# One hybrid decoder layer on one NeuronCore: queries and keys of the dilated attention turned by DMA instead of by TensorE

## The chip, the cores and the metric

The kernel runs on one core of a Trainium2 chip. The metric is the device time of one execution in microseconds (us); less is better. An execution has five engines that run side by side and meet at semaphores: TensorE (PE in the profile, its weight loads PEld), VectorE (DVE), ScalarE (ACT), GpSimd (POOL) and SyncE (SP), which here only issues DMAs.

## The reference

The layer works on 256 tokens (2 halves of 128) with a model width of 2048, all in float32. This is the part that the change touches, the dilated attention with three groups of 8 heads of 128:

```python
h = rmsnorm(x, g_mix[i])
proj = h @ w_in[i]
...
dqkv = proj[..., OFF_DIL:OFF_GATE].reshape(B, S, N_DIL_GROUPS, 3, N_HEADS_DIL, DIL_HEAD)
for g, (win, dil) in enumerate(DIL_GROUPS):
    qg = rmsnorm(dqkv[:, :, g, 0], g_q_dil[i, g])
    kg = rmsnorm(dqkv[:, :, g, 1], g_k_dil[i, g])
    vg = dqkv[:, :, g, 2]
    qg = jnp.concatenate([rope(qg[..., :DIL_ROT], positions), qg[..., DIL_ROT:]], axis=-1) * scale_dil
    kg = jnp.concatenate([rope(kg[..., :DIL_ROT], positions), kg[..., DIL_ROT:]], axis=-1)
    o, m, l = dilated_window_attention(qg, kg, vg, dil, win // dil)
...
o_dil = jnp.einsum('gbsh,gbshc->bshc', wgt.astype(x.dtype), jnp.stack(outs, axis=0))
merged = gates[:, :, 0] * (o_mla @ w_br_mla[i]) + gates[:, :, 1] * (o_dil @ w_br_dil[i])
x = x + merged @ w_o[i]
```

Around it stand two feed-forward blocks (before and after), a latent attention with its own projections, the branch gates and a last gated projection.

## The kernel before

**Units.** Nearly all work is matrix products with float32 weights. SP loads a weight tile of 128 x 1024 (512 KB) into one of 4 slots of `raw`. ScalarE rounds it into `wh` (the high part, line 953), VectorE subtracts to get `wl` (the low part, line 1390), and TensorE multiplies: xh by wh, xh by wl, xl by wh, for two token halves and two banks of 512 columns, 12 products of 128 x 512. That is a unit. One semaphore each (`raw_in`, `hi_ready`, `lo_ready`, `unit_done`) ties the four engines, and each engine has its order written out by hand. `ahead(n, k)` splits the tile of unit n + 4 as soon as TensorE is through unit n; SP loads the tile of unit n + 8 as soon as the tile of unit n + 4 is split, because that frees its slot of `raw`.

**Passes.** Queries and keys of the three groups are six passes of 16 units: q of group 0, k of group 0, q of group 1 and so on, numbered s = 0 to 5. The passes write PSUM banks 0 to 3 and 4 to 7 in turn. Pass 0 runs interleaved with the latent attention. While TensorE runs pass s + 1, the result of pass s is worked up: `evict` (ScalarE, lines 1258 to 1265) copies it to `tok` with the norm's scale and squares it back into its banks; `follow` on VectorE sums the squares at step k = 0, takes the inverse root, applies it with the gains (line 1823) and rotates the first 32 columns of each head (lines 1623 to 1628) for token half 0 at k = 3 and 4 and for half 1 at k = 5 and 6, which raises `dil_ready`. At k = 11 `qk_pass` on TensorE turns the 8 heads of both halves with 16 transposes of 128 x 128 into the same banks (line 813), and `follow` on ScalarE copies them in two halves of 128 x 1024 to `qT` or `kT` (line 1275). After pass 5 comes one more pass, the values of group 2 (`U_V2`), under which pass 5 is worked up. Before its unit 15 TensorE computes the first scores of the dilated attention (`first_scores`, line 663), VectorE masks them at k = 14 (line 1643), and the attention follows, interleaved with gate units.

**A transpose by DMA that is already there.** The feed-forward blocks turn their activations another way. ScalarE takes a float32 tile apart into a plane of the low and one of the high 16 bits (`halves_apart`, lines 1063 and 1064), SP issues two DMA transposes, one for each token half of 128 x 1024 16-bit numbers (line 372), and ScalarE puts the planes together in float32 places (`halves_together`, lines 1069 and 1070).

Of the kernel before, what the change touches and what calls it, by code (L numbers as in the profile page):

```python
# [6 lines left out]
ACT = mybir.ActivationFunctionType  # L7
# [5 lines left out]
U16 = mybir.dt.uint16  # L13
ds = bass.ds
# [36 lines left out]
def hybrid_layer(nc, out, x, p, positions, g_ffn1, w1_gate, w1_up, w1_down, g_mix, w_in, g_cq, w_uq,  # L51
# [39 lines left out]
    with ExitStack() as ctx:  # L91
        def sem(name):
            return ctx.enter_context(nc.semaphore(name))
# [7 lines left out]
        def banks(b, width):  # L101

            return flat[:, b * BANK:b * BANK + width]
# [45 lines left out]
        for q in range(len(DOWN_PAIRS)):  # L149
# [28 lines left out]
        vd = at("vd", 64 * KB, [P, GROUPS, T * UNIT])  # L178
        tok = at("tok", 88 * KB, [P, T, UNIT])
        ropeA, ropeB = (at(n, 96 * KB + 512 * j, [P, H, ROT // 2]) for j, n in enumerate(("ropeA", "ropeB")))  # L180
# [44 lines left out]
        dil_tok, dil_sq, dil_ss, dil_var, dil_dev, dil_ready, dil_turned, dil_T, dil_v = (  # L225
            sem(n) for n in ("dil_tok", "dil_sq", "dil_ss", "dil_var", "dil_dev", "dil_ready", "dil_turned",
# [90 lines left out]
        def _(sp):  # L317
# [72 lines left out]
            def projection(u0, c0):  # L390
                for k in range(KD):
                    wide(u0 + k, k, w_in, k, c0)
# [16 lines left out]
            with sp.Fori(0, GROUPS - 1) as g:  # L409
                projection(U_QK + KD + g * (2 * KD), K_COLS + g * (3 * UNIT))  # L410
                projection(U_QK + 2 * KD + g * (2 * KD), Q_COLS + 3 * UNIT + g * (3 * UNIT))
            projection(U_QK + (2 * GROUPS - 1) * KD, K_COLS + (GROUPS - 1) * 3 * UNIT)
            projection(U_V2, V_COLS + (GROUPS - 1) * 3 * UNIT)
            j = 0
            for w, c0, K in ((w_in, OFF_GATE, KD), (w_in, OFF_GATE + D, KD), (w_br_mla, 0, H), (w_br_dil, 0, H)):
                for k in range(0, K, 2):
                    square(U_MERGE + j, j, w, k, c0)
                    j += 1
# [32 lines left out]
        @block.gpsimd  # L451
        def _(pool):
            for s in (a_ready, res_ready, dil_turned, dil_T, dil_ready, m_ready, mprod_ready):
                pool.sem_inc(s, PRIMED)
            pool.memset(ones[:, :], 1.0).then_inc(ones_ready, 1)
# [3 lines left out]
        def _(pe):  # L459
# [344 lines left out]
            def qk_pass(s, a, u0, at_last=None):  # L804
                for k in range(KD):
                    if k == KD - 1 and at_last:
                        at_last()
                    if k == 11:
                        pe.wait_ge(dil_ready, PRIMED + 2 * s)
                        for h in range(H):  # L810
                            for t in range(T):
                                c0 = (4 - 4 * a) * BANK + h * S + t * P
                                mm = pe.transpose(flat[:, c0:c0 + P], tok[:, t, h * HD:(h + 1) * HD], ident[:, :])  # L813
                        mm.then_inc(dil_turned, 1)
                    wide_unit(u0 + k, k, k, hTh, hTl, 4 * a, UNIT, KD)

            pe.wait_ge(o_lo, len(items))
            with pe.Fori(0, GROUPS - 1) as g:
                pe.wait_ge(dil_T, PRIMED + 4 * g)
                qk_pass(2 * g + 1, 1, U_QK + KD + g * (2 * KD))  # L820
                pe.wait_ge(dil_T, PRIMED + 4 * g + 2)
                qk_pass(2 * g + 2, 0, U_QK + 2 * KD + g * (2 * KD))
            last = 2 * GROUPS - 1
            pe.wait_ge(dil_T, PRIMED + 2 * last - 2)
            qk_pass(last, 1, U_QK + last * KD)
# [9 lines left out]
            def first_scores():  # L835
                pe.wait_ge(dil_T, PRIMED + 4 * GROUPS)
                score(len(items), 0, dil_scores, 4)

            pe.wait_ge(dil_T, PRIMED + 2 * last)
            qk_pass(last + 1, 0, U_V2, first_scores)  # L840
# [99 lines left out]
        def _(act):  # L940
# [339 lines left out]
            with act.Fori(0, GROUPS - 1) as g:  # L1280
# [744 lines left out]
```

## Time and profile before

| | |
|---|---|
| median of 3 runs | 2408.36 us (2407.91 to 2410.57) |
| the profiled execution | 2407.3 us, its span 2405.5 us |
| PE busy | 2393.3 us (99%) |
| DVE busy | 1838.9 us (76%) |
| ACT busy | 1390.4 us (58%) |
| DMA | 467.05 MB, mean 194 GB/s |
| stage of passes 1 to 5 and the values pass | about 938 to 1212 us |

The page gives busy time and instruction counts of each engine, the span in 40 slices, the chain of work that ended last, and groups of instructions. The trace behind it answers closer questions: a timeline of an engine in a window, the instructions that touch one tile, the time from a DMA's issue to its landing.

### The profile page before, as it was taken

To read this page: it belongs to the slowest core of one execution; us is meant where nothing else is said; L and a number is where in the kernel's file an instruction comes from. 1 tells how busy PE (TensorE), PEld (TensorE's weight loads), DVE (VectorE), ACT (ScalarE), POOL (GpSimd) and SP (SyncE) were. 2 spreads that over 40 slices of the span, in tenths; PEclk is the share of its full clock that TensorE was granted. 3 is DMA by queue.
4 is the path that set the end of the run, shared out by engine and by line. 5 is a ranking of instruction groups with operands and counts; after the bars stand their busy time and mean duration, and the time that the engine had idled before them with its cause. 6 is when DMAs were issued, how large, how long until landed. Compare 5 with 4: busy or idle time off the path is not lost.

```text
span 2405.5 us, 28712 instructions
## 1 busy us (share of the span) xinstructions
PE 2393.3 (99%) x10921; PEld 1983.5 (82%) x10921; DVE 1838.9 (76%) x2233; ACT 1390.4 (58%) x1680; POOL 0.4 (0%) x5
## 2 busy tenths in 40 slices
PE   9999999999999999999999999999999999999999
PEld 7888888878888877888888888888888888788887
DVE  6889899797986666657656788558888987896855
ACT  6666666664555665454455555356666666655553
POOL 0000000000000000000000000000000000000000
PEclk9999999999999999999999999999999999999999
DMA  7776767656656654666634666567676767565664
GB/s 244 208 232 193 236 201 224 203 176 212 202 182 193 183 155 135 193 183 183 192 115 131 201 195 198 190 182 209 199 224 205 216 214 219 171 213 193 206 194 165
DMA packets 231284, 467.05 MB, mean 194 GB/s; under 512 B 52649, under 2 KB 54641, under 8 KB 231153
## 3 DMA queue, kind: packets, MB, share of 16 engines
q1 hardware_dynamic: 230704, 464.96, 63.2%
q8 instruction: 83, 1.36, 0.2%
q14 instruction: 49, 0.39, 0.0%
q10 hardware_dynamic: 448, 0.34, 0.0%
HBM read 453.70 MB, written 2.10 MB: 189 GB/s over the span
## 4 chain that ended last, share of the span: by engine, by line
PE 96%; DVE 3%; ACT 0%; issue 0%; DMA 0%; SPq 0%; ACTq 0%
PE ps L467 38%; PE ps L487 12%; PE ps L489 12%; PE ps L488 12%; PE ps L589 6%; PE ps L591 6%; PE ps L590 6%; PE ps L663 1%; PE ps L679 1%; DVE wl L1390 1%; PE ps L505 1%; PE ps L690 1%; PE ps L813 0%; DVE TL_d L1501 0%; PE ps L497 0%
## 5 line engine op out<-in xcount | busy, mean ns | idle before, releaser
L1390 DVE TENSOR_TENSOR wl<-raw,wh 128x1024 fp32r<-128x1024 f32 x773 | 934.3, 1221 | 462.8 <-ACT wh L953 458.1
L953 ACT ACTIVATE wh<-raw 128x1024 fp32r<-128x1024 f32 x773 | 810.2, 1056 | 688.2 <-PE ps L467 387.3
L487 PE MATMUL ps<-wh,hT 128*128 128x512 f32 x1160 | 453.9, 391 | 2.0 <-DVE hT L1410 1.3
L489 PE MATMUL ps<-wh,hT 128*128 128x512 f32 x1160 | 451.5, 389 | 0.0
L488 PE MATMUL ps<-wl,hT 128*128 128x512 f32 x1160 | 451.4, 389 | 0.0
L467 PE MATMUL ps<-wh,hT 128*128 128x512 f32 (+1 forms) x1536 | 415.0, 388 | 1.2 <-DVE om L1659 1.0
L467 PEld LDWEIGHTS ps<-wh,hT 128*128 128x128 f32 x1536 | 283.5, 188 | 57.5 <-issue 1.2
L487 PEld LDWEIGHTS ps<-wh,hT 128*128 128x128 f32 x1160 | 217.8, 188 | 47.1 <-DVE hT L1410 1.6
L489 PEld LDWEIGHTS ps<-wh,hT 128*128 128x128 f32 x1160 | 217.8, 188 | 45.6
L488 PEld LDWEIGHTS ps<-wl,hT 128*128 128x128 f32 x1160 | 217.9, 188 | 44.4
L467 PE MATMUL ps<-wl,hT 128*128 128x512 f32 (+1 forms) x768 | 234.6, 387 | 0.0
L1052 ACT ACTIVATE TH<-sums 128x1024 fp32r<-128x1024 f32 x108 | 114.7, 1062 | 110.5 <-DVE sums L1493 89.2
L467 PEld LDWEIGHTS ps<-wl,hT 128*128 128x128 f32 x768 | 142.9, 188 | 29.2
L467 PE MATMUL ps<-wh,aTh 128*128 128x512 f32 x480 | 148.1, 390 | 0.0
L467 PE MATMUL ps<-wh,aTl 128*128 128x512 f32 x480 | 147.8, 389 | 0.0
L467 PE MATMUL ps<-wl,aTh 128*128 128x512 f32 x480 | 147.8, 389 | 0.0
L1501 DVE TENSOR_TENSOR TL<-sums,TH 128x1024 fp32r<-128x1024 f32 x108 | 127.0, 1217 | 0.0
L467 PEld LDWEIGHTS ps<-wh,aTl 128*128 128x128 f32 x480 | 90.1, 188 | 18.7
L467 PEld LDWEIGHTS ps<-wl,aTh 128*128 128x128 f32 x480 | 90.1, 188 | 18.7
L467 PEld LDWEIGHTS ps<-wh,aTh 128*128 128x128 f32 x480 | 89.8, 188 | 18.5
L1052 ACT ACTIVATE TH_d<-sums_d 128x1024 fp32r<-128x1024 f32 x56 | 59.5, 1062 | 57.7 <-DVE sums_d L1493 46.2
L1045 ACT ACTIVATE wh<-raw 128x512 fp32r<-128x512 f32 x91 | 57.4, 631 | 45.6 <-PE ps L489 24.9
(318 smaller groups left out, 3099.5 us busy)
## 6 DMA issues: line engine op xcount, KB each, us to landing
raw<-in_w_in SPq DMA_DIRECT2D x208, 512.0 KB, 3.7
raw<-in_w_gate SPq DMA_DIRECT2D x176, 512.0 KB, 4.0
raw<-in_w_up SPq DMA_DIRECT2D x176, 512.0 KB, 4.6
raw<-in_w_down SPq DMA_DIRECT2D x176, 512.0 KB, 4.5
raw<-in_w_o SPq DMA_DIRECT2D x32, 512.0 KB, 4.4
raw<-in_w_ple_gate SPq DMA_DIRECT2D x32, 512.0 KB, 4.4
raw<-in_w_br_mla SPq DMA_DIRECT2D x16, 512.0 KB, 4.0
raw<-in_w_br_dil SPq DMA_DIRECT2D x16, 512.0 KB, 4.2
```

The source lines that it names most:

```text
L467: mm = pe.matmul(ps[:, b0 + 2 * t + m, 0:e - c], a, w[:, s, c:e], start=first, stop=last)
L487: pe.matmul(ps[:, b0 + t, :], xh, wh[:, s, c], start=first, stop=False)
L488: pe.matmul(ps[:, b0 + t, :], xh, wl[:, s, c], start=False, stop=False)
L489: mm = pe.matmul(ps[:, b0 + t, :], xl, wh[:, s, c], start=False, stop=last)
L589: pe.matmul(ps[:, bank, :], xh, yh, start=start, stop=False)
L590: pe.matmul(ps[:, bank, :], xh, yl, start=False, stop=False)
L591: return pe.matmul(ps[:, bank, :], xl, yh, start=False, stop=stop)
L953: act.activation(wh[:, j % SLOTS, :], raw[:, j % SLOTS, :], ACT.Copy).then_inc(hi_ready, 1)
L1045: act.activation(wh[:, s, BANK:UNIT], raw[:, s, BANK:UNIT], ACT.Copy).then_inc(hi_ready, 1)
L1052: act.activation(dst[:, 2 * a:2 * a + 2, :], src[:, 2 * a:2 * a + 2, :], ACT.Copy).then_inc(TH_ready, 1)
L1390: dve.tensor_tensor(wl[:, j % SLOTS, :], raw[:, j % SLOTS, :], wh[:, j % SLOTS, :].bitcast(F32), ALU.subtract).then_inc(lo_ready, 1)
L1501: dve.tensor_tensor(dst[:, 2 * a:2 * a + 2, :], src[:, 2 * a:2 * a + 2, :], hi[:, 2 * a:2 * a + 2, :].bitcast(F32), ALU.subtract).then_inc ...
```

## The change

The 96 transposes on TensorE go. ScalarE takes each token half of `tok` apart into two planes of 16 bits (`heads_apart`), SP issues one DMA transpose of 128 x 2048 16-bit numbers for each half (`turn_heads`), and ScalarE puts the planes together in `qT` or `kT` (`heads_together`). The loops over groups on ScalarE and SP are unrolled; on TensorE and VectorE they stay. `tok_T[t]` lies on the place of `tok[:, t]`. `evict` now waits for `dil_T` and TensorE for `dil_ready` at the start of a pass.

```diff
-            def projection(u0, c0):
+            def turn_heads(s, t):
+
+                sp.wait_ge(tok_apart, 2 * s + t + 1)
+                sp.dma_start_transpose(tok_T[t][:, :, :, :].rearrange("p b h s -> p (b h) s"),
+                                       planes_t[:, :, :].rearrange("p b c -> p (b c)")).then_inc(tok_in, 16)
+
+            def projection(u0, c0, after=-1):
+
                 for k in range(KD):
+                    if k == 2 and after >= 1:
+                        turn_heads(after - 1, 1)
+                    if k == KD - 2 and after >= 0:
+                        turn_heads(after, 0)
                     wide(u0 + k, k, w_in, k, c0)
...
+                    if j == 1:
+                        turn_heads(2 * GROUPS - 1, 1)
                     square(U_MERGE + j, j, w, k, c0)
...
-            def qk_pass(s, a, u0, at_last=None):
+            def qk_pass(a, u0, at_last=None):
                 for k in range(KD):
                     if k == KD - 1 and at_last:
                         at_last()
-                    if k == 11:
-                        pe.wait_ge(dil_ready, PRIMED + 2 * s)
-                        for h in range(H):
-                            for t in range(T):
-                                c0 = (4 - 4 * a) * BANK + h * S + t * P
-                                mm = pe.transpose(flat[:, c0:c0 + P], tok[:, t, h * HD:(h + 1) * HD], ident[:, :])
-                        mm.then_inc(dil_turned, 1)
                     wide_unit(u0 + k, k, k, hTh, hTl, 4 * a, UNIT, KD)
...
             def first_scores():
                 pe.wait_ge(dil_T, PRIMED + 4 * GROUPS)
+                pe.wait_ge(dil_ready, PRIMED + 4 * GROUPS)
                 score(len(items), 0, dil_scores, 4)
...
-                act.wait_ge(dil_turned, PRIMED + s)
+                act.wait_ge(dil_T, PRIMED + 2 * s)
...
-                if k == 11:
-                    act.wait_ge(dil_turned, PRIMED + s + 1)
-                    for e in range(2):
-                        heads = slice(e * H // 2, (e + 1) * H // 2)
-                        act.activation((qT, kT)[a][:, heads, ds(g, 1), :].rearrange("p h a s -> p h (a s)"),
-                                       banks(4 * a + 2 * e, UNIT).rearrange("p (h s) -> p h s", s=S), ACT.Copy)\
-                           .then_inc(dil_T, 1)
+                if k == 6:
+                    heads_apart(s, 0)
+                if k == 9:
+                    heads_together(s, a, g, 0)
+                if k == (9 if s == 2 * GROUPS - 1 else 10):
+                    heads_apart(s, 1)
+                if k == (12 if s == 2 * GROUPS - 1 else 13):
+                    heads_together(s, a, g, 1)
+
+            def heads_apart(s, t):
+
+                act.wait_ge(dil_ready, PRIMED + 2 * s + t + 1)
+                for b in range(2):
+                    ins = act.activation(planes_t[:, b, :], tok_16[:, t, :, b], ACT.Copy)
+                ins.then_inc(tok_apart, 1)
+
+            def heads_together(s, a, g, t):
+
+                act.wait_ge(tok_in, 16 * (2 * s + t + 1))
+                for b in range(2):
+                    dst = (qT_16, kT_16)[a][:, :, ds(g, 1), t * P:(t + 1) * P, b].rearrange("p h a s -> p h (a s)")
+                    ins = act.activation(dst, tok_T[t][:, b, :, :], ACT.Copy)
+                ins.then_inc(dil_T, 1)
```

On ScalarE, in the values pass under which pass 5 is worked up, these rows stood between the splits of steps k = 9 and k = 13 (`kT<-ps` is the copy of turned keys out of PSUM):

```order
L953 ACTIVATE wh<-raw 128x1024 [waits unit_done,raw_in1]
L953 ACTIVATE wh<-raw 128x1024 [waits unit_done,raw_in2]
L953 ACTIVATE wh<-raw 128x1024 [waits unit_done,raw_in3]
L1275 ACTIVATE kT<-ps 128x4x256 [waits dil_turned]
L1275 ACTIVATE kT<-ps 128x4x256
L953 ACTIVATE wh<-raw 128x1024 [waits unit_done,raw_in0]
L953 ACTIVATE wh<-raw 128x1024 [waits unit_done,raw_in1]
```

The same steps in the changed kernel; `tok_T_122` and `tok_T_123` are the turned planes of token halves 0 and 1, `planes_t` the planes before the DMA:

```order
L962 ACTIVATE wh<-raw 128x1024 [waits unit_done,raw_in1]
L1301 ACTIVATE kT<-tok_T_122 128x8x128 [waits tok_in]
L1301 ACTIVATE kT<-tok_T_122 128x8x128
L1293 ACTIVATE planes_t<-tok 128x1024 [waits dil_ready]
L1293 ACTIVATE planes_t<-tok 128x1024
L962 ACTIVATE wh<-raw 128x1024 [waits unit_done,raw_in2]
L962 ACTIVATE wh<-raw 128x1024 [waits unit_done,raw_in3]
L962 ACTIVATE wh<-raw 128x1024 [waits unit_done,raw_in0]
L1301 ACTIVATE kT<-tok_T_123 128x8x128 [waits tok_in]
L1301 ACTIVATE kT<-tok_T_123 128x8x128
L962 ACTIVATE wh<-raw 128x1024 [waits unit_done,raw_in1]
```

Half 0 is put together and half 1 taken apart at k = 9, where nothing stood; half 1 is put together at k = 12, one step after the place of the old copies, and behind a wait for a DMA.

SP's queue from the end of its loop over groups (line 409) to the merge stage, before:

```order
L320 REGISTER_ALU
L409 REGISTER_ALU
L409 COMPARE_AND_BRANCH
L321 DMA raw<-in_w_in 128x1024 [waits lo_ready] x32
L328 DMA raw<-in_w_in 128x2x512 [waits lo_ready] x16
```

The same stretch now, without the loop. The tiles of 128 x 1024 are those of passes 4 and 5 and of the values pass, the tiles of 128 x 2 x 512 those of the merge stage:

```order
L397 DMA_TRANSPOSE tok_T_122<-planes_t 128x16x128 [waits tok_apart]
L325 DMA raw<-in_w_in 128x1024 [waits lo_ready] x4
L397 DMA_TRANSPOSE tok_T_123<-planes_t 128x16x128 [waits tok_apart]
L325 DMA raw<-in_w_in 128x1024 [waits lo_ready] x12
L397 DMA_TRANSPOSE tok_T_122<-planes_t 128x16x128 [waits tok_apart]
L325 DMA raw<-in_w_in 128x1024 [waits lo_ready] x2
L332 DMA raw<-in_w_in 128x2x512 [waits lo_ready]
L397 DMA_TRANSPOSE tok_T_123<-planes_t 128x16x128 [waits tok_apart]
L332 DMA raw<-in_w_in 128x2x512 [waits lo_ready] x15
```

Weight tiles stood alone in this queue; now 4 and 12 of them alternate between one transpose and the next, and these are the last four of the twelve. Every weight tile behind a transpose now also waits until ScalarE has taken that half apart and SP has issued the transpose.

## Rows read from the trace of the kernel before

**Rows 1.** The page: busy us, share of span, instructions; then the chain by engine.

```profile
PE 2393.3 (99%) x10921; PEld 1983.5 (82%) x10921; DVE 1838.9 (76%) x2233; ACT 1390.4 (58%) x1680; POOL 0.4 (0%) x5
...
PE 96%; DVE 3%; ACT 0%; issue 0%; DMA 0%; SPq 0%; ACTq 0%
```

**Rows 2.** Windows: stretch, length, each engine's busy us (count), clock, DMA share, GB/s.

```profile
938.00:1209.00 271.00, 269.99 (x1242) 224.90 (x1242) 174.62 (x307) 139.69 (x142) 0.00 (x0) 1.00 0.62 184
939.90:985.20 45.30, 45.30 (x208) 37.73 (x209) 29.27 (x51) 24.42 (x25) 0.00 (x0) 1.00 0.60 180
```

**Rows 3.** Tile tok, PE: durations min/median/max in ns, first and last start.

```profile
L813 PE MATMUL ps<-ident,tok x96: 270/272/273, 970.0 to 1198.1; 128*128 128x128 f32 x96
```

**Rows 4.** Timeline of PE (start, us, instruction) around the first and last batch.

```profile
969.97 1.91 PE L813 MATMUL ps<-ident,tok 128*128 128x128 f32 x16
971.63 0.71 PE L467 MATMUL ps<-wh,hT 128*128 128x512 f32 x2
...
1196.42 1.91 PE L813 MATMUL ps<-ident,tok 128*128 128x128 f32 x16
1198.08 0.71 PE L467 MATMUL ps<-wh,hT 128*128 128x512 f32 x2
```

**Rows 5.** Timeline of ACT, pass 1 and the start of pass 2.

```profile
959.28 1.06 ACT L953 ACTIVATE wh<-raw 128x1024 fp32r<-128x1024 f32 x1 [1.65 <-PE ps L467]
...
967.44 1.06 ACT L953 ACTIVATE wh<-raw 128x1024 fp32r<-128x1024 f32 x1 [1.66 <-PE ps L467]
970.17 1.06 ACT L953 ACTIVATE wh<-raw 128x1024 fp32r<-128x1024 f32 x1 [1.67 <-PE ps L467]
...
986.57 2.10 ACT L1261 ACTIVATE tok<-ps,small 128x1024 f32<-128x1024 f32 x2
```

**Rows 6.** Timeline of DVE: end of half 0's rotation, splits of pass 2.

```profile
959.62 0.28 DVE L1628 TENSOR_TENSOR tok<-tok,ropeB 128x128 f32<-128x128 f32 x1
...
995.10 2.35 DVE L1390 TENSOR_TENSOR wl<-raw,wh 128x1024 fp32r<-128x1024 f32 x2
```

**Rows 7.** Timeline of ACT in the first feed-forward block: planes apart, planes together.

```profile
70.81 1.04 ACT L1063 ACTIVATE planes<-gs 128x1024 uint16<-128x1024 uint16 x1
...
72.70 1.99 ACT L953 ACTIVATE wh<-raw 128x1024 fp32r<-128x1024 f32 x2
...
93.29 1.35 ACT L1069 ACTIVATE aR<-planes_T 128x1024 uint16<-128x1024 uint16 x1
...
95.71 1.04 ACT L953 ACTIVATE wh<-raw 128x1024 fp32r<-128x1024 f32 x1
```

**Rows 8.** Tile planes_T, windows around pairs at 117 and 73 us: issue ns, landing us.

```profile
L372 SPq DMA_TRANSPOSE planes_T<-planes x2: 1245/1782/2318, 117.5 to 118.8; - x2
DMA to landing us min/median/max: 4.4/4.5/4.7
...
L372 SPq DMA_TRANSPOSE planes_T<-planes x2: 1358/2304/3250, 73.3 to 74.7; - x2
DMA to landing us min/median/max: 5.3/5.6/5.9
```

**Rows 9.** Tile raw, 940 to 1200 us: time to landing of 512 KB tiles.

```profile
DMA to landing us min/median/max: 3.3/3.6/6.3
```

**Rows 10.** Timeline of ACT, DVE and PE, end of the values pass.

```profile
1193.95 1.06 ACT L953 ACTIVATE wh<-raw 128x1024 fp32r<-128x1024 f32 x1 [1.66 <-PE ps L467]
...
1209.06 0.83 PE L663 MATMUL ps<-kT,qT 128*128 128x128 f32 x6
1209.32 1.06 ACT L953 ACTIVATE wh<-raw 128x1024 fp32r<-128x1024 f32 x1 [1.66 <-PE ps L467]
...
1210.41 1.23 DVE L1390 TENSOR_TENSOR wl<-raw,wh 128x1024 fp32r<-128x1024 f32 x1 [1.49 <-ACT wh L953]
...
1211.56 0.55 DVE L1643 CUSTOM_DVE_ANT_1 prob_d<-ps,m_dil 128x384 f32<-128x384 f32 x1
...
1214.94 0.50 PE L487 MATMUL ps<-wh,hT 128*128 128x512 f32 x1 [0.65 <-DVE vd L1632]
```

More of the change, by code:

```diff
@@ L178, in hybrid_layer @@
         vd = at("vd", 64 * KB, [P, GROUPS, T * UNIT])
+        qT_16, kT_16 = (a[:, :, :, :].bitcast(U16).rearrange("p h g (s b) -> p h g s b", b=2) for a in (qT, kT))
         tok = at("tok", 88 * KB, [P, T, UNIT])
+        tok_16 = tok[:, :, :].bitcast(U16).rearrange("p t (c b) -> p t c b", b=2)
+        planes_t = at("planes_t", 97 * KB, [P, 2, UNIT], U16)
+        tok_T = [at(f"tok_T{t}", (88 + 4 * t) * KB, [P, 2, H, P], U16) for t in range(T)]
         ropeA, ropeB = (at(n, 96 * KB + 512 * j, [P, H, ROT // 2]) for j, n in enumerate(("ropeA", "ropeB")))
@@ L224, in hybrid_layer @@
                              "mla_turned", "rT_q", "rT_k", "nT_even", "nT_odd"))
-        dil_tok, dil_sq, dil_ss, dil_var, dil_dev, dil_ready, dil_turned, dil_T, dil_v = (
-            sem(n) for n in ("dil_tok", "dil_sq", "dil_ss", "dil_var", "dil_dev", "dil_ready", "dil_turned",
+        dil_tok, dil_sq, dil_ss, dil_var, dil_dev, dil_ready, tok_apart, tok_in, dil_T, dil_v = (
+            sem(n) for n in ("dil_tok", "dil_sq", "dil_ss", "dil_var", "dil_dev", "dil_ready", "tok_apart", "tok_in",
                              "dil_T", "dil_v"))
@@ L408, in _ @@
             projection(U_QK, Q_COLS)
[L409 to L413, printed above, removed]
+            for s in range(1, 2 * GROUPS):
+                projection(U_QK + s * KD, (Q_COLS, K_COLS)[s % 2] + s // 2 * (3 * UNIT), s - 1)
+            projection(U_V2, V_COLS + (GROUPS - 1) * 3 * UNIT, 2 * GROUPS - 1)
             j = 0
@@ L452, in _ @@
         def _(pool):
-            for s in (a_ready, res_ready, dil_turned, dil_T, dil_ready, m_ready, mprod_ready):
+            for s in (a_ready, res_ready, dil_T, dil_ready, m_ready, mprod_ready):
                 pool.sem_inc(s, PRIMED)
@@ L818, in _ @@
             with pe.Fori(0, GROUPS - 1) as g:
[L819 to L822, printed above, removed]
+                pe.wait_ge(dil_ready, PRIMED + 4 * g)
+                qk_pass(1, U_QK + KD + g * (2 * KD))
+                pe.wait_ge(dil_ready, PRIMED + 4 * g + 2)
+                qk_pass(0, U_QK + 2 * KD + g * (2 * KD))
             last = 2 * GROUPS - 1
-            pe.wait_ge(dil_T, PRIMED + 2 * last - 2)
-            qk_pass(last, 1, U_QK + last * KD)
+            pe.wait_ge(dil_ready, PRIMED + 2 * last - 2)
+            qk_pass(1, U_QK + last * KD)
             def dil_scores(h, t):
@@ L836, in first_scores @@
                 pe.wait_ge(dil_T, PRIMED + 4 * GROUPS)
+                pe.wait_ge(dil_ready, PRIMED + 4 * GROUPS)
                 score(len(items), 0, dil_scores, 4)
-            pe.wait_ge(dil_T, PRIMED + 2 * last)
-            qk_pass(last + 1, 0, U_V2, first_scores)
+            pe.wait_ge(dil_ready, PRIMED + 2 * last)
+            qk_pass(0, U_V2, first_scores)
             def first_gates(u):
@@ L1270, in follow @@
                     root(dvar, ddev, dil_var, s + 1, dil_dev)
-                if k == 11:
-                    act.wait_ge(dil_turned, PRIMED + s + 1)
-                    for e in range(2):
-                        heads = slice(e * H // 2, (e + 1) * H // 2)
-                        act.activation((qT, kT)[a][:, heads, ds(g, 1), :].rearrange("p h a s -> p h (a s)"),
-                                       banks(4 * a + 2 * e, UNIT).rearrange("p (h s) -> p h s", s=S), ACT.Copy)\
-                           .then_inc(dil_T, 1)
+                if k == 6:
[17 more added lines that the diff above has]
+                ins.then_inc(dil_T, 1)
             evict(0, 0)
-            with act.Fori(0, GROUPS - 1) as g:
+            for g in range(GROUPS - 1):
                 for k in range(KD):
```

## The prediction, made before the changed kernel ran

> **What bounds the kernel now.** I read the page first: PE is busy for 99% of the span, and 96% of the chain that ended last is PE [rows 1]. So an engine other than PE matters only where it makes PE wait, and what leaves PE's queue shortens the time unless something steps in. Then I read the windows of the stage that the change touches: over 271 us of passes 1 to 5 and most of the values pass PE is busy for all but 1.0 us, its clock is granted in full, and in pass 1 alone PE works 45.30 of 45.30 us while DVE works 29.3 and ACT 24.4 [rows 2]. The timelines of PE, ACT and DVE then show how close the other engines run behind.
>
> **What the change removes from PE.** 96 transposes [rows 3], in six batches of 16. A single one shows 272 ns, but they overlap, so I take the distance between starts: the batch starts at 969.97 and the next product at 971.63, which is 1.66 us; the last batch gives 1198.08 - 1196.42 = 1.66 us again [rows 4]. The products behind keep their pace. 6 x 1.66 = 9.96 us, all on PE and so on the path. The ceiling of the gain is 10.0 us.
>
> **What it adds on ACT.** Each token half needs two activations to take it apart and two to put it together. The same operations on the same 128 x 1024 shapes are in the feed-forward block: apart 72.70 - 70.81 = 1.9 us for two, together 95.71 - 93.29 = 2.4 us for two [rows 7]. A pass gets 2 x (1.9 + 2.4) = 8.6 us and loses its two copies out of PSUM, which I put at 1.9 us by the activations of that shape in the same rows. ACT goes from 24.4 to about 31 us of a pass that becomes 43.6 us long, so it fits on average. What hides it is the ring of four slots: a unit's tile is split three units of PE work ahead, at (45.30 - 1.66) / 16 = 2.73 us a unit. Unrolling the loop on ACT also takes out some table loads that the loop's start makes necessary; they lie beside PE's work, and I count them at nothing.
>
> **What it adds on SP and the DMA queue.** This has no row of its own: the transpose is of 2048 columns, and those in the trace are of 1024. The nearest rows are pairs of them, which move the same bytes in the same number of blocks. From the first issue to the last landing a pair takes about 118.8 + 4.4 - 117.5 = 5.7 us at the least and 74.7 + 5.9 - 73.3 = 7.3 us at the most, and SP is busy issuing for 1.25 + 2.32 = 3.6 us and 1.36 + 3.25 = 4.6 us [rows 8]. Call the time from issue to landing L. Below 5.7 it may come, since one instruction replaces two and no weight tile was issued right ahead of the second half's transpose; I let it go down to 4.4, one half alone. I take 6.0 for half 0, behind whose issue a tile is still landing, and 5.7 for half 1.
>
> Now the schedule of pass 1, which is the same as before up to here. Half 0 is rotated at 959.90 [rows 6]. ACT's split of k = 6 starts at 959.28 [rows 5] and is followed after 0.97 us by the planes: 960.25 to 962.15. SP issues at 962.2, the planes land at 968.2. The split of k = 9 starts at 967.44 [rows 5] and leaves ACT free at 968.4, so half 0 is put together at 968.4 to 970.8 without a wait. The split of k = 10, before at 970.17 [rows 5], comes at 970.8, half 1 is taken apart at 971.8 to 973.7 and lands at 979.4; its place in the queue, behind the split of k = 13 (three units after 970.17, at about 978.3), begins at 979.3. It ends at 981.8, in time for the last two splits. Queued behind these waits on ACT are the splits of two to four units, and for each of them PE still has about 2.5 us in hand at the closest place (below).
>
> Behind the transposes on SP stand weight tiles. The worst three are those that SP would issue between 973.3 and 978 and now issues from 973.7 + 3.6 = 977.3 on. A tile lands in 3.6 us at the median and 6.3 at the most [rows 9], and the first is split after 981.8. Three in a row come in close to their splits but not behind PE's need, which is another three units off. I count the queue at nothing; were that cover gone, each microsecond of late tile beyond it would be one on PE.
>
> Against the change speaks a rule of the Trainium skill, "Vector Engine: DVE Perf Modes", section "The three transpose paths": it gives the DMA crossbar 1309 ns for one 128 x 128 block of 16-bit numbers against 390 ns on TensorE, and its rules for kernel authors prefer TensorE. An estimate from that page is 16 blocks x 1.3 = 21 us for L. The trace has 16 blocks in 5.7 to 7.3 us, so it does not bear that out for many blocks in one command; the sum stays with the rows.
>
> **Where something is late: the last boundary.** Under the values pass the steps stand closer. In the time of the changed kernel without the last batch (which falls after k = 10), the split of k = 9 is at 1193.95 [rows 10] and half 0 is put together at 1194.9 to 1197.3, half 1 taken apart until 1199.2. With L = 5.7 it lands at 1204.9 and is put together until 1207.3. PE wants its first scores at 1209.06 - 1.66 = 1207.4 [rows 10]: just in time. But the split of k = 13 and of k = 14 now start at 1207.3 and 1208.3. Before, VectorE's split started 1.09 us after ACT's last one (1210.41 - 1209.32) and the mask 1.15 us later at 1211.56 [rows 10]. Now that is 1208.3 + 1.09 + 1.15 = 1210.55, against 1211.56 - 1.66 = 1209.9 had all moved up by the gain. This mask, its exponential and the copy of the values are what PE waits for at 1214.94 [rows 10]. So 0.65 us of the gain is lost here; with L = 7.3 it is 2.25 us, with L at 5.0 or less nothing.
>
> **The sum.** 9.96 - 0.65 = 9.3 us. From the profiled execution's 2407.3 us that gives 2398.0 us. The median of the runs is 1.06 us above it, so 2408.36 - 9.3 = **2399.1 us**.
>
> **Rivals.**
>
> A: the last boundary costs more, and the passes a little. With L = 7.3 everywhere the boundary takes 2.25 us. Work out when a pass stalls: half 1 is issued at 962.2 + L + 2.4 + 1.0 + 1.9 and together at 969.9 + 2L; two more splits put `evict` at 971.9 + 2L. Without delay it would be at 986.57 - 1.66 = 984.9 [rows 5]. The slack behind it: the second split of the next pass's tiles ends at 995.10 + 1.2 = 996.3 [rows 6], and PE, which began that pass at 985.2 (the end of pass 1 in [rows 2]), needs it five units on at 998.8, so 2.5 us. A pass stalls by 2L - 15.5 us, from L = 7.75. For 7.3 none does; for 8.0 it is 0.5 us in each of five passes and 3 us at the boundary, a gain of 4.5 us: 2403.9 us. For it speaks that a large command could fill the ring where two small ones didn't (the second of a pair already takes 2.3 us to issue where the first takes 1.2 [rows 8]); against it, that the weights leave the DMA engines 38% free here [rows 2].
>
> B, on the other side: the transpose of 2048 columns takes far longer than the pair, and its landing becomes the bound in each pass. The gain is gone where five passes stall by 2 us each, at L = 8.75; above that the kernel is slower. With twice the slowest pair, L = 14.6, it would be 5 x 13.7 = 69 us of stalls less 10: about 2467 us. Only a nonlinear cost of the command speaks for it. The skill's 21 us would put it further still.
>
> C: the gain is not there because something else already paces PE beside the transposes. Then the time would stay near 2408. Against it: PE shows no idle time in pass 1 [rows 2], and DVE would have 29.3 us of work in 43.6 us.
>
> **Numbers.** The forecast has 0.75 (2397.6 to 2401.5), A 0.14, B 0.06, C 0.05. A measurement of this kernel can tell about 0.2% (4.8 us) from no change. Faster by more than that takes a time under 2403.5: forecast and most of A, 0.86. Within it: C, the rest of A and a narrow part of B, 0.08. Slower: 0.06. The range goes from 2397.6, the full 10.0 us and 0.8 us of spread, to 2404.5, just past the case of L = 8.0.
>
> **What would show it.** Right: PE's busy time about 10 us lower, no `tok` transposes, a pass of about 43.6 us with PE at 100%; ACT's planes at 1.04 and 1.35 us an instruction; the new transposes landing 5 to 7 us after issue; ACT hardly waiting before it puts planes together, save in the values pass; a distance from PE's first scores to the first gate product up to 1 us longer than before. Wrong: landings over 7.75 us, weight products that wait for `wl` at the start of a pass, or ACT waiting for `raw` behind a transpose.

## The result and the profile after

The changed kernel takes 2396.22 us (median of 4 runs, 2395.95 to 2397.99) against 2408.15 us (4 runs, 2407.91 to 2410.57) of the kernel before: a ratio of 0.9951, 95% interval 0.9939 to 0.9964, a gain of 11.9 us. Forecast were 2399.1 us and a range from 2397.6 to 2404.5. The sign was right; the gain is larger than forecast and the time lies below the range.

The page of the changed kernel (busy us, share of span, instructions; the chain by engine; then the group of planes taken apart and the first of the two that put them together: busy us, mean ns | idle before):

```profile
PE 2383.5 (99%) x10825; PEld 1973.5 (82%) x10825; DVE 1839.6 (77%) x2233; ACT 1424.1 (59%) x1713; POOL 0.4 (0%) x5
...
PE 96%; DVE 3%; ACT 0%; issue 0%; DMA 0%; SPq 0%; ACTq 0%
...
L1293 ACT ACTIVATE planes_t<-tok 128x1024 uint16<-128x1024 uint16 x24 | 23.9, 1041 | 0.0
...
L1301 ACT ACTIVATE qT<-tok_T 128x1024 uint16<-128x1024 uint16 x12 | 15.4, 1347 | 0.2 <-DMA tok_T<-planes_t 0.2
```

PE has exactly 96 instructions fewer and is busy 9.8 us less [rows 1]; it is still 96% of the chain. The planes cost 1.04 and 1.35 us an instruction, as the same shapes did [rows 7]. In the third group the number behind the bar is how long ACT waited for turned planes: 0.2 us, once.

The windows below run from the start of pass 1 to PE's first scores, in the kernel before and then in the changed one (stretch, length, busy us and count of PE, PEld, DVE, ACT and POOL, granted clock, DMA share, GB/s):

```profile
939.90:1209.00 269.10, 269.10 (x1236) 224.27 (x1237) 174.27 (x305) 138.71 (x141) 0.00 (x0) 1.00 0.62 185
```

```profile
942.00:1200.50 258.50, 258.50 (x1140) 214.12 (x1141) 173.91 (x305) 173.93 (x174) 0.00 (x0) 1.00 0.74 215
```

PE is busy in all of both. The stage is 10.6 us shorter, between the starts themselves too (1209.06 - 939.90 = 269.16 us and 1200.50 - 941.97 = 258.53 us), though ACT does 35 us more in it and the DMA share rises from 0.62 to 0.74. A pass takes 43.5 us from one `evict` to the next (986.84 to 1030.36), as forecast (43.6).

The new transposes on SP's queue (duration of the issue in ns min/median/max, first and last start), and their landing:

```profile
L397 SPq DMA_TRANSPOSE tok_T<-planes_t x12: 1564/1631/2931, 964.4 to 1192.6; - x12
...
DMA to landing us min/median/max: 3.6/3.7/6.5
```

This is the number that the prediction lacked: L is 3.7 us at the median, not 5.7 to 6.0. ACT's timeline shows what follows, in pass 1 and at the end of the values pass:

```profile
970.52 2.56 ACT L1301 ACTIVATE qT<-tok_T 128x1024 uint16<-128x1024 uint16 x2
...
973.89 1.99 ACT L1293 ACTIVATE planes_t<-tok 128x1024 uint16<-128x1024 uint16 x2
...
981.40 2.56 ACT L1301 ACTIVATE qT<-tok_T 128x1024 uint16<-128x1024 uint16 x2
...
986.84 2.10 ACT L1270 ACTIVATE tok<-ps,small 128x1024 f32<-128x1024 f32 x2
...
1190.55 1.98 ACT L1293 ACTIVATE planes_t<-tok 128x1024 uint16<-128x1024 uint16 x2
...
1196.29 2.56 ACT L1301 ACTIVATE kT<-tok_T 128x1024 uint16<-128x1024 uint16 x2
```

`evict` starts at 986.84; pass 1 began 2.07 us later than before (see below), so on the old scale that is 984.77, where 984.9 was the undelayed time. In the values pass half 1 is taken apart by 1192.5, lands at about 1196.3 and is together at 1198.85, 1.65 us before PE's first scores. PE and VectorE there:

```profile
1200.50 0.83 PE L678 MATMUL ps<-kT,qT 128*128 128x128 f32 x6
...
1202.99 0.55 DVE L1668 CUSTOM_DVE_ANT_1 prob_d<-ps,m_dil 128x384 f32<-128x384 f32 x1
...
1206.38 0.49 PE L502 MATMUL ps<-wh,hT 128*128 128x512 f32 x1 [0.64 <-DVE vd L1657]
```

From the scores to the mask it is 2.49 us and to the gate product 5.88 us; before it was 2.50 and 5.88 [rows 10]. The last boundary costs nothing.

### The profile page after: what moved, and what is told of

It is laid out like the page before. It is cut to its first block, busy times and chain, and to the rows that moved or that the text cites. A ratio compares the mean times of both kernels' runs of the same rounds, so it can differ in the third digit from the quotient of the medians.

```text
span 2396.2 us, 28325 instructions
## 1 busy us (share of the span) xinstructions
PE 2383.5 (99%) x10825; PEld 1973.5 (82%) x10825; DVE 1839.6 (77%) x2233; ACT 1424.1 (59%) x1713; POOL 0.4 (0%) x5
## 4 chain that ended last, share of the span: by engine, by line
PE 96%; DVE 3%; ACT 0%; issue 0%; DMA 0%; SPq 0%; ACTq 0%
PE ps L482 38%; PE ps L502 12%; PE ps L504 12%; PE ps L503 12%; PE ps L604 6%; PE ps L606 6%; PE ps L605 6%; PE ps L678 1%; PE ps L694 1%; DVE wl L1415 1%; PE ps L520 1%; PE ps L705 1%; DVE TL_d L1526 0%; PE ps L512 0%; ACT wh L962 0%
```

## The experiments

The runs were compared by three distances in their profiles, beside their times: the start of pass 1 to the first scores (the stage of the change), the first scores to the first product of `w_o` (attention and merge), and from there to the first sigmoid of the last projection (the feed-forward block behind).

| kernel | median us (runs) | ratio, 95% interval | stage | scores to w_o | w_o to end block |
|---|---|---|---|---|---|
| before | 2408.15 (4) | | 269.2 | 302.0 | 838.5 |
| change | 2396.22 (4) | 0.9951, 0.9939 to 0.9964 | 258.5 | 302.1 | 837.7 |
| change, measured again | 2399.75 (5) | 0.9962, 0.9949 to 0.9976 | 258.5 | 302.0 | 838.6 |
| change, a third time | 2397.60 (5) | 0.9953, 0.9940 to 0.9967 | 258.5 | 302.0 | 837.7 |
| 16 transposes back on PE | 2408.50 (11) | 1.0000, 0.9991 to 1.0009 | 269.2 | 302.0 | 838.4 |
| before, nothing turned | 2398.99 (5) | 0.9961, 0.9947 to 0.9974 | 258.5 | 302.0 | 839.0 |
| before, loops unrolled | 2408.33 (11) | 1.0002, 0.9993 to 1.0011 | 269.1 | 302.0 | 837.7 |
| two transposes a half | 2395.92 (1) | | 258.5 | 302.0 | 837.8 |
| last pass like the others | 2396.81 (1) | | 259.6 | 301.5 | 837.9 |
| each half turned twice | 2420.56 (1) | | 279.9 | 302.8 | 837.7 |
| each half turned three times | 2467.97 (1) | | 326.6 | 303.4 | 837.6 |
| transposes spread as pairs | 2461.52 (2) | 1.0220, 1.0202 to 1.0239 | 324.8 | 302.0 | 837.7 |
| merge blocks by DMA too | 2399.33 (5) | 0.9961, 0.9947 to 0.9974 | 258.5 | 303.4 | 837.7 |

Where only one or two runs stand, the time alone decides little; those rows are read by their stage.

**Is it PE's queue?** The changed kernel with 16 transposes of the identity put back into each pass at k = 11, into the banks and behind the wait of the old ones; nothing reads them. All of the new work on ACT and SP stays.

```diff
+                    if k == 11:
+                        pe.wait_ge(dil_ready, PRIMED + 2 * s)
+                        for h in range(H):
+                            for t in range(T):
+                                c0 = (4 - 4 * a) * BANK + h * S + t * P
+                                pe.transpose(flat[:, c0:c0 + P], ident[:, :], ident[:, :])
                     wide_unit(u0 + k, k, k, hTh, hTl, 4 * a, UNIT, KD)
```

> The changed kernel with 16 transposes of the identity block put back on TensorE at k = 11 of each pass, in the old place and number; their results are not used. If the gain is nothing but TensorE's queue, the time goes back to that of the kernel before, within 1 us, and the stage from pass 1 to the first scores is 269.2 us again. If the gain also comes from ACT and SP (loops unrolled, table loads gone, no copies out of PSUM), it stays 1 to 2 us under the kernel before.

Its stage, as a window in the same columns:

```profile
939.80:1209.00 269.20, 269.17 (x1236) 224.29 (x1237) 173.98 (x305) 174.55 (x174) 0.00 (x0) 1.00 0.73 208
```

The time is that of the kernel before (ratio 1.0000, and the stage within 0.1 us), though ACT (174.6 us) and the DMA (0.73) have the load of the changed kernel (173.9 us, 0.74). So the new work costs nothing beside PE, and the gain in the stage is what left PE's queue.

The other half of that: the kernel before without its transposes. ACT copies what stands in PSUM, so that queries and keys of the dilated attention are not computed; all else runs.

```diff
-                    if k == 11:
-                        pe.wait_ge(dil_ready, PRIMED + 2 * s)
-                        for h in range(H):
-                            for t in range(T):
-                                c0 = (4 - 4 * a) * BANK + h * S + t * P
-                                mm = pe.transpose(flat[:, c0:c0 + P], tok[:, t, h * HD:(h + 1) * HD], ident[:, :])
-                        mm.then_inc(dil_turned, 1)
...
-                act.wait_ge(dil_turned, PRIMED + s)
+                act.wait_ge(dil_T, PRIMED + 2 * s)
```

> The kernel before without its 96 transposes on TensorE; ScalarE copies whatever is in PSUM, so queries and keys of the dilated attention are wrong. Theory 1, a batch costs TensorE 1.66 us and another 0.10 us in the two products behind it: 6 x 1.76 = 10.6 us faster than before. Theory 2, the prediction's 1.66 us alone: 10.0 us. Theory 3, the 11.9 us of the medians come with the transposes: 11.9 us.

```profile
941.70:1200.20 258.50, 258.50 (x1140) 214.07 (x1141) 174.32 (x305) 138.72 (x141) 0.00 (x0) 1.00 0.64 192
```

The stage is that of the changed kernel, to a few hundredths (1200.22 - 941.70 = 258.52 us against 258.53). Turning by DMA comes as cheap as not turning at all, so none of the ceiling was lost, and the ceiling is 10.6 us, not 9.96. That is the first of the three theories; the medians differ by 9.1 us (2408.12 - 2398.99), within the scatter shown below.

**Where the other 0.7 us of the ceiling are.** The timeline of PE in the kernel before, the rows behind those of [rows 4]:

```profile
972.18 0.62 PE L467 MATMUL ps<-wl,hT 128*128 128x512 f32 x2
972.64 1.08 PE L467 MATMUL ps<-wh,hT 128*128 128x512 f32 x4
```

A pair of products starts 0.46 us after the one ahead of it (972.64 - 972.18). The pair right behind the batch takes 972.18 - 971.63 = 0.55 us. So a batch costs 1.66 + 0.10 = 1.76 us, and six are 10.5 to 10.6 us.

**Is it the unrolled loops?** The kernel before with the loops of ACT and SP over the groups unrolled, and nothing else.

```diff
-            with sp.Fori(0, GROUPS - 1) as g:
+            for g in range(GROUPS - 1):
...
-            with act.Fori(0, GROUPS - 1) as g:
+            for g in range(GROUPS - 1):
```

> The kernel before with ScalarE's and SP's loops over groups unrolled, nothing else. If the gain beyond the transposes comes from that (three table loads less on ScalarE, other code), it is 1.3 us faster. If these engines are covered there, no difference within 0.5 us; I expect none.

```profile
941.60:1210.80 269.20, 269.15 (x1237) 224.34 (x1238) 174.47 (x305) 135.10 (x138) 0.00 (x0) 1.00 0.62 185
```

Ratio 1.0002. ACT is busy 3.6 us less than before and has three instructions fewer (table loads), the stage is the same (269.14 us between the starts): the loops' cost lay beside PE, as the prediction had it.

**How much of 11.9 us is the change?** The stage explains 10.6. The changed kernel was measured twice more.

> The changed kernel once more, to narrow the difference. Theory 1 (TensorE's 10.6 us alone) expects 10.6 us within 0.5 us; if the medians stay 11.9 us apart, something else of about 1.3 us is in the change. Executions whose first products run at half clock, as in the first profile, should stand about 2 us above the others.

> The changed kernel again, beside the kernel before on the same chip. The traces say 10.7 us for the stage in each of their pairs; the two comparisons so far say 11.9 and 8.4 us in the medians. If these differ only by which executions began at half clock (about 2 us) and by about 1 us of other short losses, this comparison gives 10.7 us within 1.5.

The differences of medians were 8.4 and 11.0 us, with the same stage of 258.5 us. The first of the two lies outside what its expectation allowed (10.6 us within 0.5), and in the other direction than the 11.9. All 14 runs of the change lie between 2395.9 and 2400.4 us, with a median of about 2398.1; the 35 runs of the kernel before, in the four comparisons, have a median of 2408.3, which is 10.2 us more. So 11.9 us is 10.6 us and a scatter of some 2 us of single executions. The profiles show three sources. One is PE's first products; the first 3 us of them as windows, in the kernel before:

```profile
8.90:12.00 3.10, 3.10 (x14) 2.51 (x15) 1.86 (x3) 0.52 (x1) 0.00 (x0) 1.00 1.04 399
```

and in the changed one, from its third product on:

```profile
9.89:13.20 3.31, 3.31 (x9) 2.58 (x8) 1.29 (x2) 0.00 (x0) 0.00 (x0) 0.51 1.03 387
```

In the profiled execution of before the clock is granted in full and 14 products run in 3.1 us; in that of after it is 0.51, the lower of its two levels (1.2 of 2.4 GHz), and there are 9. The first turning of `c_tok`, which comes before anything that the change touches, starts at 764.8 us in the one and at 766.9 in the other. It is no property of the change: that milestone lies at 764.7 to 765.0 us in the profiles of the kernels with 16 transposes back, with two transposes a half, with the last pass like the others and with the pairs, and at 766.5 to 767.5 us in the other profiles, those of the change among them and that of the kernel before with its loops unrolled. In all of the late ones but one, the first products take 0.63 us each instead of 0.40. The exception is the change measured again (766.5 us), and it shows the second source: its first products run at full pace, start 0.7 us later (9.57 against 8.90), and from 512.9 to 516.3 us the clock is granted at 0.50, with 10 products in that stretch. The expectation that slow first products alone set such executions apart was too simple.

The third source is about 1 us in the feed-forward block behind, 837.6 to 839.0 us whichever the kernel. In the three profiles with 838.4 to 838.6 us the clock is at its lower level for a stretch there; in the kernel before it is 0.50 from 2102.2 to 2105.6 us, with 10 products where the changed kernel has 17 (2093.8 to 2097.2, clock 1.00). The same wait of 1.4 us of PE stands ahead of that place in both, so these traces don't say why one execution falls and another doesn't. The profile with 839.0 us has no such stretch; its loss stays unexplained. The profiled executions of before and after differ by 9.3 us in their spans, and their parts add up: -10.6 in the stage, +2.1 ahead of it, -0.8 in the block behind.

**Why did the pair land more slowly?** Each transpose of 2048 columns is issued as two of 1024, one a plane.

```diff
-                sp.dma_start_transpose(tok_T[t][:, :, :, :].rearrange("p b h s -> p (b h) s"),
-                                       planes_t[:, :, :].rearrange("p b c -> p (b c)")).then_inc(tok_in, 16)
+                for b in range(2):
+                    sp.dma_start_transpose(tok_T[t][:, b, :, :], planes_t[:, b, :]).then_inc(tok_in, 16)
```

> The changed kernel with each transpose of 2048 columns issued as two of 1024, one for each plane. Theory 1: the prediction missed the landing (3.7 us instead of 5.7) because a pair is slower than one command, the second of the pair being held while it is issued; then the second takes about 2.3 us to issue, the pair lands 5 to 6 us after the first issue, and the last boundary costs up to 0.65 us. Theory 2: the pairs of the feed-forward block were slow because of the weight traffic around them; then the pair lands in about 4 us here too and nothing moves. Stage from pass 1 to the first scores: 258.5 us in both; from the scores to the first gate product 5.9 us or up to 6.5.

```profile
L398 SPq DMA_TRANSPOSE tok_T<-planes_t x24: 1231/1238/1837, 962.3 to 1191.7; - x24
...
DMA to landing us min/median/max: 2.7/2.8/5.3
```

From the first issue to the second landing a pair takes 1.24 + 2.8 = 4.0 us, against 3.7 us of one command. Pairing is not what made it 5.7 to 7.3 us in the feed-forward block [rows 8]: a half of the same size lands in 2.8 us here and took 4.4 to 5.9 there, and its issue took up to 3.25 us there against 1.84 here. What differs is what is moving beside it: over the two pairs of [rows 8] (73.3 to 80.6 and 117.5 to 123.2 us) the DMA share is 1.11 and 1.04, over the two transposes of pass 1 in the changed kernel (964.3 to 968.1 and 975.7 to 979.5 us) 0.91 and 0.80. Weight tiles in flight are the likely cause, which this run doesn't isolate.

**How near was the last boundary?** The values pass takes half 1 apart at k = 9 and puts it together at k = 12, one step ahead of the other passes. Here it is like the others, and SP issues the last transpose one tile later to match.

```diff
-                    if j == 1:
+                    if j == 2:
                         turn_heads(2 * GROUPS - 1, 1)
...
-                if k == (9 if s == 2 * GROUPS - 1 else 10):
+                if k == 10:
                     heads_apart(s, 1)
-                if k == (12 if s == 2 * GROUPS - 1 else 13):
+                if k == 13:
                     heads_together(s, a, g, 1)
```

> The changed kernel with the steps of the values pass as in the other passes: half 1 apart at k = 10 and together at k = 13. By the prediction's schedule with the measured 3.7 us, half 1 is together at 1208.05 on the clock where the scores are wanted at 1207.4: 0.6 to 0.8 us later scores (stage 259.2 us) and a total of 0.4 to 0.8 us more. If ScalarE's place at the last boundary doesn't matter, 258.5 us.

Timelines of PE and ACT in it:

```profile
1197.08 2.54 ACT L1301 ACTIVATE kT<-tok_T 128x1024 uint16<-128x1024 uint16 x2
...
1199.66 0.94 PE L678 MATMUL ps<-kT,qT 128*128 128x128 f32 x6 [0.93 <-ACT kT L1301]
```

PE's first scores now wait 0.93 us for ACT, and the stage is 1.1 us longer (1199.66 - 940.04 = 259.62 us); 0.5 of it comes back behind, so 0.6 us in all. The boundary that the prediction named is a real one, and the earlier steps of the changed kernel are what keeps it clear at L = 3.7.

**What would a slow landing have cost?** Each half is turned twice or three times, the next only when the one ahead has landed.

```diff
-                sp.dma_start_transpose(tok_T[t][:, :, :, :].rearrange("p b h s -> p (b h) s"),
-                                       planes_t[:, :, :].rearrange("p b c -> p (b c)")).then_inc(tok_in, 16)
+                for r in range(2):
+                    if r:
+                        sp.wait_ge(tok_in, 16 * (2 * (2 * s + t) + r))
+                    sp.dma_start_transpose(tok_T[t][:, :, :, :].rearrange("p b h s -> p (b h) s"),
+                                           planes_t[:, :, :].rearrange("p b c -> p (b c)")).then_inc(tok_in, 16)
...
-                act.wait_ge(tok_in, 16 * (2 * s + t + 1))
+                act.wait_ge(tok_in, 32 * (2 * s + t + 1))
```

> The changed kernel with every transpose done twice, the second issued when the first has landed, so that the planes are there about 7.4 us after the first issue. The prediction's threshold for a stall in a pass is 7.75 us, so passes stay at 43.5 us; at the last boundary the scores come 1.6 us late and the rest up to 2.3 us. Total 1.6 to 2.5 us above the change. If weight tiles behind the blocked SP matter, more than that, in each pass.

> As before but three times, planes there after about 11.1 us. The prediction's formula gives a stall of 2 x 11.1 - 15.5 = 6.7 us in each of five passes and some 6 us at the last boundary: 35 to 42 us above the change, slower than the kernel before. If the formula is wrong and the ring of slots hides it, less than 10 us.

Both runs came out slower than expected: the stage grows by 21.4 us and by 68 us. Of the doubled one, ACT's timeline (with `evict` of three passes) and its waits (us, times, longest):

```profile
974.22 2.57 ACT L1304 ACTIVATE qT<-tok_T 128x1024 uint16<-128x1024 uint16 x2 [3.03 <-DMA tok_T<-planes_t]
...
986.96 2.57 ACT L1304 ACTIVATE qT<-tok_T 128x1024 uint16<-128x1024 uint16 x2 [4.53 <-DMA tok_T<-planes_t]
...
991.40 2.10 ACT L1273 ACTIVATE tok<-ps,small 128x1024 f32<-128x1024 f32 x2
...
1009.89 2.01 ACT L1296 ACTIVATE planes_t<-tok 128x1024 uint16<-128x1024 uint16 x2 [1.67 <-DVE tok L1656]
...
1037.59 2.09 ACT L1273 ACTIVATE tok<-ps,small 128x1024 f32<-128x1024 f32 x2
...
1178.88 2.11 ACT L1273 ACTIVATE tok<-ps,small 128x1024 f32<-128x1024 f32 x2
...
PE ps L485 <- DVE wl L1418: 11.2, 16, 2.2
...
PE ps L681 <- ACT kT L1304: 4.6, 1, 4.6
```

Half 0 takes 9.3 us from its first issue (964.95) to ready, half 1 7.4 us (from 979.61). By the formula of rival A, with the two added in place of 2L, PE would lose 9.3 + 7.4 - 15.5 = 1.2 us at the start of pass 2. It loses 1.5: two units start 0.45 and 0.51 us late there, the first pair of products behind each wait takes another 0.12, and an earlier pair 0.25. But it does not stay at that. Between its `evict` and the next lie 46.19 us (1037.59 - 991.40), against 43.52 in the changed kernel, and the three distances after that grow to 47.10 us in the mean ((1178.88 - 1037.59) / 3).

The formula lets each `evict` start on time. Here it starts 4.0 us behind that of the changed kernel (48.87 us from the start of pass 1 instead of 44.87), and VectorE's sums and rotation start with it. The row at 1009.89 shows it: ACT waits 1.67 us for the rotation before it can take half 0 apart. In the changed kernel the same step stands here, without a wait:

```profile
1005.88 1.99 ACT L1293 ACTIVATE planes_t<-tok 128x1024 uint16<-128x1024 uint16 x2
```

So the steps from one `evict` to the next form a chain of their own, of 46.2 us and more, and it is longer than a pass of PE. PE falls behind by 1.5 us in pass 2, by 2.8 to 4.8 in each of the next three and by 4.5 in the values pass up to the scores. Together with 4.9 us at the scores (4.6 of them listed as a wait) that makes the 21.4 us. PE's listed waits are 15.8 us of them; the rest is mostly the slower pairs behind each wait and what a start is late beyond the idle time that the profile counts. The other cause that the expectation named, weight tiles held up behind SP, looks small here, though no run isolates it: ACT's listed waits for them are 6.1 us in the whole stage, the longest 1.5, and in pass 2 VectorE idles for only 0.35 us from 997.7 us to the end of the rotation at 1009.85.

In the tripled one something else joins, as the window of its stage shows:

```profile
942.00:1269.00 327.00, 280.03 (x1140) 225.77 (x1140) 171.56 (x305) 172.12 (x173) 0.00 (x0) 0.93 0.74 207
```

The granted clock is 0.93 in the mean, and the same 1140 instructions keep PE busy for 280.0 instead of 258.5 us: PE stood still for 47 us, and its work took 21.5 us more. A mean of 0.93 over 327 us is, as an estimate, 0.07 x 327 = 23 us of full clock, so the slower clock accounts for that.

**What does a switch from products to transposes cost?** The 16 transposes, of the identity again, are spread in the changed kernel as eight pairs ahead of units 7 to 14.

```diff
+                    if k == 7:
+                        pe.wait_ge(dil_ready, PRIMED + 2 * s)
+                    if 7 <= k < 15:
+                        h = k - 7
+                        for t in range(T):
+                            c0 = (4 - 4 * a) * BANK + h * S + t * P
+                            pe.transpose(flat[:, c0:c0 + P], ident[:, :], ident[:, :])
```

> The changed kernel with the 16 identity transposes of each pass put back on TensorE, but as eight pairs, one ahead of each of the units 7 to 14. If the 0.10 us that the first two products behind a batch lose is paid once for every switch from transposes to products, the stage from pass 1 to the first scores is 269.2 + 6 x 7 x 0.10 = 273.4 us. If it belongs to a long batch alone, or to the stage's loop, it is 269.2 us or less.

The total says nothing on that: the wait for `dil_ready` was moved from k = 11 to k = 7, ahead of the end of the rotation, and PE stood 37.9 us in six waits for it. The expected 273.4 us was not put to the test. The pairs can still be read in the timeline of PE:

```profile
964.54 0.69 PE L829 MATMUL ps<-ident 128*128 128x128 f32 x2 [5.43 <-DVE tok L1660]
...
973.32 0.38 PE L829 MATMUL ps<-ident 128*128 128x128 f32 x2
973.45 0.71 PE L482 MATMUL ps<-wh,hT 128*128 128x512 f32 x2
974.00 0.63 PE L482 MATMUL ps<-wl,hT 128*128 128x512 f32 x2
```

A pair takes 973.45 - 973.32 = 0.13 us, and the two products behind it 0.55 instead of 0.46. The same 0.1 us stands behind 2 transposes as behind 16: it belongs to the switch, not to the count. The wait of the first row shows in the clock, as the window behind it has it:

```profile
964.54:970.14 5.60, 5.60 (x14) 4.34 (x15) 0.00 (x0) 0.00 (x0) 0.00 (x0) 0.50 0.48 129
```

After 5.43 us in which PE stood still the next 5.6 us of products run with the clock at its lower level.

**More of the same?** The merge stage turns three more batches of 8 blocks on PE. Here they too go by planes and DMA.

```diff
-                        if p == 0:
-                            pe.wait_ge(m_sum, i)
-                            pe.wait_ge(m_ready, PRIMED + i - 1)
-                            turn_blocks(gs, 6, m_turned)
...
+                    if v == 9:
+                        sp.wait_ge(m_apart, i)
+                        for t in range(T):
+                            sp.dma_start_transpose(planes_T[:, :, :, t * P:(t + 1) * P].rearrange("p b k s -> p (b k) s"),
+                                                   planes[:, t, :, :].rearrange("p b c -> p (b c)"))\
+                              .then_inc(m_in, 16)
...
```

> The changed kernel with the merge stage's three batches of 8 transposes (one in each of the turns 1 to 3) done by DMA in the same manner: ScalarE takes the block apart at v = 0, SP turns it, ScalarE puts it together at v = 6 and rounds it at v = 7. A batch takes TensorE from 1312.32 to 1313.26 and about 0.08 us behind it, so the stretch from the first scores to the output projection falls from 302.1 to about 299.0 us if ScalarE and VectorE stay covered. Rival: in this stage the sums of the fast products already come just in time, and two more activations at v = 0 delay them: 302 us or more.

From the scores to `w_o` it takes 303.4 us, 1.4 more than before and 4.4 more than expected, and the median (2399.33) is no better than the change alone. Its waits show a new one of PE (us, times, longest):

```profile
PE ps L511 <- DVE ends_m L1943: 2.3, 3, 0.8
```

Three batches less on PE are more than paid back. Product by product against the changed kernel, each of the three turns gains 0.8 to 0.9 us where its batch stood, then loses 0.2 to 0.3 us at the fast products on `TH_m` and 0.9 to 1.1 us at this wait. That ACT's and VectorE's extra steps cause it, because PE has no queue of long units there to hide them, is likely and was not tested by itself. No version was found that beats the change.

## Why the prediction missed

Two terms of the sum were mis-sized, both against the gain: the ceiling (9.96 us, measured 10.6) and the loss at the last boundary (0.65 us, measured 0). The range was cut at a lower end that the first of them made too high. The rest of the miss is the scatter of executions.

**What bounds the kernel, and where the gain comes from: right.** PE's queue is the bound; transposes back on PE give the old time, and no turning gives the new stage.

**The ceiling, 6 x 1.66 = 9.96 us: too small.** This step failed in size. The distance from the batch's start to the next product's start leaves out that the pair behind the batch is 0.1 us late. With it, it is 1.76 us a batch, 10.5 to 10.6 us. The two stages differ by 10.6. The sentence "The products behind keep their pace" was wrong for the first pair, and the row that says so was one below those read.

**ACT's added work and the queue at nothing: right.** The planes cost 1.04 and 1.35 us an instruction, ACT has 35 us more busy time in the stage, and it waits for planes for 0.2 us. `evict` is within 0.2 us of its undelayed time. SP needs 1.6 us to issue a transpose, not 3.6. The weight tiles of the stage do land later than before (3.4/4.3/5.7 us, before 3.3/3.6/6.3 [rows 9]), but ACT never waits for one.

**L = 6.0 and 5.7 us: too long.** It is 3.7 us, below even the lower bound of 4.4. The bounds came from the feed-forward block, where the same kind of DMA runs at a higher DMA share. The rows of the raw tiles in this very stage, which are of the same 512 KB, would have been nearer: 3.3/3.6/6.3 us [rows 9], and the transposes land at 3.6/3.7/6.5. On the rule weighed in the prediction (the Trainium skill, "VectorE: DVE Perf Modes", section "The three transpose paths", 1309 ns a block): 16 blocks in 3.7 us are 0.23 us a block, so for many blocks in one command the measurement decides against it. Another page of the Trainium skill bears on it, "Advanced Engine Details and Errata", section "X-Bar Transpose (TRN2)": that such transposes run as fast as regular DMAs. The trace agrees, as far as 3.7 us beside the 3.6 us of the weight tiles can tell.

**The last boundary, 0.65 us: not there.** The step was worked out as a condition, nothing at L of 5.0 or less, and L is 3.7. So the term is zero by its own rule. The place was right: one step later on ACT, and PE waits 0.93 us there.

**The sum.** The two errors add: 9.96 - 0.65 = 9.3 forecast, 10.6 in the stage. The rest, to the 11.9 of the medians, is scatter.

**The lower end of the range: too tight.** It was set at the ceiling of 10.0 us and 0.8 us of spread. With 10.6 it would have been 2396.9, still above 2396.22. A spread read from three runs was too small: the 14 runs of the change cover 4.5 us. Whether the range holds is in part luck. Of the three medians of the change, 2396.22 lies below it, 2397.60 on its edge and 2399.75 inside, as does the median of all 14, 2398.1.

**The rivals.** A and B asked for an L of 7.3 us and more; it was half of that. Their formula gave the first stall nearly right (1.2 us for 1.5) and the total far too low: at a mean L of 8.35 us it gives 1.2 us in each pass, and from `evict` to `evict` the later passes were 2.7 to 4.1 us longer. The break-even of B at 8.75 is wrong too; with each half turned twice the time was already 12.7 us above that of the kernel before. C has no ground: the stage is what it would be without turning.

## What to carry to other kernels

In this stage, where PE was busy all the time, ACT and VectorE idle for a third of it and no wait for another engine close behind, a transpose that moved off PE gave back its whole place in the queue, even though it costs ACT four times as much. In the merge stage the same move gained nothing. Read that place up to the point where the products behind are back at their old distance. Take a DMA's landing from transfers that run in the same stage, not from the same instruction elsewhere. And work out a stall for several passes in a row: lateness is handed on.

## What the runs showed of the hardware

- A DMA transpose of 128 x 2048 16-bit numbers keeps SP for 1.6 us and lands after 3.7 us, where a weight tile of the same 512 KB took 3.6 us in the kernel before and 4.3 us beside the transposes; one of 1024 columns takes 1.24 and 2.8 us.
- Behind a switch from 128 x 128 transposes to 128 x 512 products the first pair of products takes 0.1 us longer, after 2 transposes as after 16.
- PE's first products ran at a granted clock of 0.51 in some executions and at 1.00 in others, which moves the same milestone from 764.8 to 766.9 us. Single stretches at the lower level turn up later too, in some executions of one kernel and not in others (512.9 to 516.3 us in one of the change).
- A wait of PE can cost more than its length: after 5.43 us of standing still the clock was at 0.50 for the next 5.6 us of products, and in the run with each half turned three times 21.5 us came on top of 47 us of waits.
